# Shifting the state turns by one attention head and reordering the prompt's key compression in a hybrid decoder layer

**Profile.** One profiled execution on the slowest core, in us unless ns is written; L12 is line 12 of the kernel. 1 busy time (PEld: TensorE's weight loads), 2 busy tenths in 40 slices (PEclk: granted clock), 3 DMA queues, 4 the chain that ended last, 5 costly groups with the idle time before them and its releaser, 6 DMA issues.

```text
span 2774.5 us, 30771 instructions
## 1 busy us (share of the span) xinstructions
PE 1927.0 (69%) x11949; PEld 1249.1 (45%) x11949; DVE 1097.0 (40%) x1917; ACT 439.5 (16%) x977; POOL 752.1 (27%) x596
## 2 busy tenths in 40 slices
PE   3799999998877981767658897673665125655663
PEld 1377777867756980656645564111221101210120
DVE  1200002415555188667671007208777860000014
ACT  0100000122244111343320011201221000000011
POOL 1000000000000006444343223337545752222234
PEclk8899999988977995778778999766787557777685
DMA  9969997434024579999999999999999999999997
GB/s 361 349 250 329 331 339 242 152 100 143 1 94 124 183 263 383 412 412 413 411 419 401 419 417 418 412 421 378 382 388 409 377 394 405 401 416 421 421 421 316
DMA packets 286511, 924.41 MB, mean 333 GB/s; under 512 B 22415, under 2 KB 158659, under 8 KB 212187
## 3 DMA queue, kind: packets, MB, share of 16 engines
q0 software_dynamic: 78384, 569.78, 50.3%
q1 hardware_dynamic: 177506, 313.16, 31.7%
q10 hardware_dynamic: 30476, 39.54, 4.0%
HBM read 913.76 MB, written 17.21 MB: 336 GB/s over the span
## 4 chain that ended last, share of the span: by engine, by line
DMA 42%; PE 34%; DVE 10%; POOL 8%; issue 4%; ACT 1%; ACTq 1%; another core or an unknown queue 0%; DVEq 0%; POOLq 0%; PEldq 0%
DMA sb_ring<-in_peer_v_dram,sb_modT 19%; DMA sb_ring<-in_peer_u_dram,sb_dist 16%; PE ps L445 13%; POOL sb_ring L2620 8%; DVE sb_ring L2112 4%; PE ps L214 3%; PE ps L2542 3%; DMA sb_ring<-in_w_ada_dram 2%; DMA sb_ring<-in_cache_sel_kv_dram 2%; PE ps L1865 2%; DMA sb_pT<-in_cache_sel_kv_dram 1%; PE ps L2298 1%; PE ps L785 1%; PE ps L775 1%; PE ps L2269 1%
## 5 line engine op out<-in xcount | busy, mean ns | idle before, releaser
L2112 DVE SCALAR_TENSOR_TENSOR sb_ring<-sb_ring,sb_pT 128x2048 f32<-128x2048 f32 x264 | 603.4, 2295 | 216.2 <-DMA sb_ring<-in_peer_u_dram,sb_dist 196.3
L2620 POOL DMA_INDIRECT sb_ring<-in_peer_u_dram,sb_dist x256 | 436.1, 1704 | 522.4 <-DVE sb_ring L2112 339.1
L2542 PE MATMUL ps<-sb_ring,sb_xT 128*32 128x512 f32 x2048 | 334.8, 748 | 217.0 <-DMA sb_ring<-in_peer_v_dram,sb_modT 213.7
L2620 POOL DMA_INDIRECT sb_ring<-in_peer_v_dram,sb_modT x256 | 255.9, 1000 | 582.3 <-PE ps L2542 560.0
L445 PE MATMUL ps<-sb_hT,sb_ring 128*128 128x264 f32 x1664 | 374.8, 387 | 0.0
L445 PEld LDWEIGHTS ps<-sb_hT,sb_ring 128*128 128x128 f32 x1664 | 314.8, 190 | 66.0 <-issue 13.0
L2542 PEld LDWEIGHTS ps<-sb_ring,sb_xT 128*32 128x32 f32 x2048 | 50.3, 120 | 441.1 <-DMA sb_ring<-in_peer_v_dram,sb_modT 394.2
L2377 PE MATMUL ps<-sb_ident,sb_ring 128*128 128x128 f32 x512 | 104.3, 361 | 139.3 <-DMA sb_ring<-in_cache_cmp_kv_dram 114.7
L1670 PE MATMUL ps<-sb_work,sb_pT 128*64 128x512 f32 x160 | 99.9, 711 | 97.7 <-ACT sb_work L1558 68.6
L2377 PEld LDWEIGHTS ps<-sb_ident,sb_ring 128*128 128x128 f32 x512 | 78.7, 185 | 162.7 <-DMA sb_ring<-in_cache_cmp_kv_dram 131.8
L2431 ACT ACTIVATE sb_pT<-ps 128x256 f32<-128x256 f32 x256 | 127.6, 661 | 100.8 <-PE ps L2377 100.5
(11 more groups left out here) (579 smaller groups left out, 2447.5 us busy)
## 6 DMA issues: line engine op xcount, KB each, us to landing
sb_ring<-in_w_ada_dram SPq DMA_DIRECT2D x48, 2048.0 KB
sb_ring<-in_w_in_dram SPq DMA_DIRECT2D x26, 2048.0 KB
sb_ring<-in_w_out_dram SPq DMA_DIRECT2D x19, 1024.0 KB
sb_ring<-in_peer_wq_dram SPq DMA_DIRECT2D x18, 1024.0 KB
sb_ring<-in_cache_cmp_kv_dram SPq DMA_DIRECT2D x68, 256.0 KB
sb_ring<-in_w_out_dram SPq DMA_DIRECT2D x8, 2048.0 KB
sb_ring<-in_peer_wq_dram SPq DMA_DIRECT2D x8, 2048.0 KB
sb_ring<-in_cache_cmp_kv_dram ACTq DMA_DIRECT2D x60, 256.0 KB
```

The costliest lines, as they stand in the source:

```text
L2112: dve.scalar_tensor_tensor(R3(rows), R3(rows), 1.0, h2r[t] if t < NT else R3(h2w), ALU.mult, ALU.mult, accum_out=(dots if t < NT else dots ...
L2542: mm = pe.matmul(bank(G % 2)[32 * q:32 * q + 32, :], w, rows[:, 512 * q:512 * q + 512], start=j == 0, stop=j == last)
L2620: pool.indirect_dma_start(rbuf[e % NBUF], None, io["peer_u" if kind == "u" else "peer_v"][0], bass.IndirectOffsetOnAxis(index, 0)).then_in ...
```

**Old kernel.**

| what | value |
|---|---|
| median of three runs | 2770.5 us |
| the profiled execution | 2776.18 us, span 2774.5 us |
| TensorE busy | 1927.0 us (69%) |
| VectorE busy | 1097.0 us (40%) |
| ScalarE busy | 439.5 us (16%) |
| GpSimd busy | 752.1 us (27%) |
| DMA in the chain that ended last | 42% |
| from 784 to 812 us: TensorE, VectorE, ScalarE busy | 25.93, 17.90, 14.14 us |
| first head's transposes, output projection's first product | 813.63 us, 900.29 us |

**Computes.**

```python
def compress_blocks(kv, cmp_pe, cmp_w1, cmp_b1, cmp_w2):
    ...
    hid = jax.nn.gelu(jnp.einsum('bnlshd,slde->bnshe', blocks, cmp_w1) + cmp_b1[:, None, :])
    ckv = jnp.einsum('bnshe,sed->bnshd', hid, cmp_w2)
...
    def step(S, xs):
        U_c, W_c, qk_c, qg_c, kd_c, gl_c = xs
        v_new = U_c - jnp.einsum('bhcd,bhde->bhce', W_c, S)
        o_c = jnp.einsum('bhcd,bhde->bhce', qg_c, S) + jnp.einsum('bhcm,bhme->bhce', qk_c, v_new)
        S = S * gl_c[..., None, None] + jnp.einsum('bhcd,bhce->bhde', kd_c, v_new)
        return S, o_c
...
    o, s_new = chunk_gated_delta(q, k, v, g, beta, s0.astype(f32))
    o = rmsnorm(o, gn_w) * jax.nn.silu(heads(z).astype(f32))
...
        q = (hb @ w_q).astype(f32).reshape(PEER_BLOCK, PEER_HEADS, 2, PEER_QDIM // 2)
        s = jnp.einsum('nhpd,pkd->nhpk', q, sub_keys.astype(f32))
```

**Change tried.** VectorE adds the slice of a state turn one head later than ScalarE decays it (`i + 2` for `i + 3`), and TensorE makes a turn's outer products behind the head's transposes and outputs. The compression of the prompt's keys goes ahead of the output norm's products; its small results move from banks 5 and 6 to bank 4. The norm's inverse is split off; its spread goes to banks 6 and 7, behind the scores of the first two heads. ScalarE's decays 1 and 2 move behind the compression and behind the first two exponentials. The weights of the expert queries get a third place in SBUF, loaded at the start of the sampled tokens' attention.

```diff
             s = ring[:, 0:2, 512 * a:512 * a + 512]
             dve.tensor_tensor(s, s, ps[:, 2:4, :], ALU.add).then_inc(sem("outer_added"), 1)
 
-        def dve_o_norm(dve):
+        def dve_o_inverse(dve):
             dve.wait_ge(sem("o_root"), 1)
             dve.reciprocal(oroot, oroot).then_inc(sem("o_inverse"), 1)
+
+        def dve_o_norm(dve):
             o8 = mix3[:, 8:16, :]
             for h in range(HEADS):
                 dve.wait_ge(sem("o_spread"), h + 1)
-                dve.tensor_tensor(o8[:, h, :], o8[:, h, :], bank(h % 2)[:, 0:TC], ALU.mult).then_inc(sem("o_normed"), 1)
+                dve.tensor_tensor(o8[:, h, :], o8[:, h, :], bank(6 + h % 2)[:, 0:TC], ALU.mult).then_inc(sem("o_normed"), 1)
             dve.wait_ge(sem("o_normed"), HEADS)
             dve.wait_ge(sem("z_ready"), 1)
             dve.scalar_tensor_tensor(o8, o8, gnT, pT3[:, B_Z:NBLK, :], ALU.mult, ALU.mult).then_inc(sem("delta_mixed"), 1)
...
             for h in range(HEADS):
                 if h >= 2:
                     pe.wait_ge(sem("o_normed"), h - 1)
-                pe.matmul(bank(h % 2)[:, 0:TC], ident[0:HEADS, h:h + 1].to_broadcast([HEADS, P]), oroot, start=True, stop=True
+                pe.matmul(bank(6 + h % 2)[:, 0:TC], ident[0:HEADS, h:h + 1].to_broadcast([HEADS, P]), oroot, start=True, stop=True
                           ).then_inc(sem("o_spread"), 1)
 
         def act_step(act):
...
 
             for n in range(3):
                 kv_turn(n)
-            pe_outer(pe, 0)
-            pe_o_sums(pe)
-            for n in range(3, 9):
-                kv_turn(n)
-            pe_outer(pe, 1)
-            pe_o_spread(pe)
             pe.wait_ge(sem("cmpk_ready"), 2)
             for s in range(2):
                 full_at(pe, G_W1 + s)
...
                         mm = pe.matmul(bank(4)[32 * g:32 * g + 16, s * P:(s + 1) * P], cmpk[:, (s * CMP + l) * 16:(s * CMP + l + 1) * 16],
                                        ring[:, (G_W1 + s) % RING, l * HD:(l + 1) * HD], start=l4 == 0, stop=l4 == CMP // 4 - 1)
             mm.then_inc(sem("hpart_sum"), 1)
-            pe_outer(pe, 2)
+            for n in range(3, 6):
+                kv_turn(n)
+            pe_outer(pe, 0)
             pe.wait_ge(sem("hpart_moved"), 1)
-            pe.wait_ge(sem("kv_rows"), 9)
             for s in range(2):
-                mm = pe.matmul(bank(5)[:, s * 96:(s + 1) * 96], hpart[:, s * P:(s + 1) * P], fold, start=True, stop=True)
+                mm = pe.matmul(bank(4)[:, 256 + s * 96:256 + (s + 1) * 96], hpart[:, s * P:(s + 1) * P], fold, start=True, stop=True)
             mm.then_inc(sem("hidp_sum"), 1)
+            pe_o_sums(pe)
+            for n in range(6, 9):
+                kv_turn(n)
             pe.wait_ge(sem("hidp_ready"), 2)
             pe.wait_ge(sem("w2b_in"), 16)
-            pe.matmul(bank(6)[:, 0:16], w2b[:, 0:HD], hidp[:, 0:16], start=True, stop=True)
+            pe.matmul(bank(4)[:, 0:16], w2b[:, 0:HD], hidp[:, 0:16], start=True, stop=True)
             for h in range(KVH):
-                mm = pe.matmul(bank(6)[0:NCP, 128 + h * HD:256 + h * HD], hidp[:, 16 + h * NCP:16 + (h + 1) * NCP], w2b[:, HD:2 * HD],
+                mm = pe.matmul(bank(4)[0:NCP, 128 + h * HD:256 + h * HD], hidp[:, 16 + h * NCP:16 + (h + 1) * NCP], w2b[:, HD:2 * HD],
                                start=True, stop=True)
             mm.then_inc(sem("cmpp_sum"), 1)
+            pe_outer(pe, 1)
             pe.wait_ge(sem("cmpp_moved"), 2)
             pe.wait_ge(sem("q_scaled_att"), 1)
-            pe.wait_ge(sem("o_normed"), HEADS)
 
             def scores(i):
                 t, h = divmod(i, HEADS)
...
 
             scores(0)
             scores(1)
+            pe.wait_ge(sem("kv_rows"), 9)
+            pe_o_spread(pe)
+            pe_outer(pe, 2)
+            pe.wait_ge(sem("o_normed"), HEADS)
             for i in range(N_ATT):
                 t = i // HEADS
                 if i + 2 < N_ATT:
                     scores(i + 2)
-                if i + 3 < 8:
-                    pe_outer(pe, i + 3)
                 s = score[i % 3]
                 pe.wait_ge(sem("p_ready"), i + 1)
                 if i >= 1:
...
                 pe.transpose(bank(6)[0:NCP, 0:P], s[:, 512:520], ident[:]).then_inc(sem("pt_T"), 1)
                 if i >= 1:
                     outputs(i - 1)
+                if i + 3 < 8:
+                    pe_outer(pe, i + 3)
             outputs(N_ATT - 1)
 
         def act_kv(act):
...
                 dst = kvr[:, t, 4 * i:4 * i + 4, :] if t < 2 else kvs[:, 4 * i:4 * i + 4, :]
                 act.activation(dst, v3(bank(5 + n % 3), 0, 4, P)[0:rows], ACT.Copy).then_inc(sem("kv_rows"), 1)
 
-            for n in range(3):
+            for n in range(6):
                 kv_rows(n)
-            act_o_root(act)
-            for n in range(3, 9):
-                kv_rows(n)
-            act_decays(act, 1)
-            act_decays(act, 2)
             act.wait_ge(sem("hidp_sum"), 1)
             for s in range(2):
-                act.activation(hidp[:, 16 * s:16 * s + 16], bank(5)[:, 96 * s:96 * s + 16], ACT.Gelu_apprx_tanh,
+                act.activation(hidp[:, 16 * s:16 * s + 16], bank(4)[:, 256 + 96 * s:272 + 96 * s], ACT.Gelu_apprx_tanh,
                                bias=hid_bias[:, s:s + 1]).then_inc(sem("hidp_ready"), 1)
+            act_o_root(act)
+            for n in range(6, 9):
+                kv_rows(n)
             act.wait_ge(sem("cmpp_sum"), 1)
-            act.activation(ckTp, bank(6)[:, 0:16], ACT.Copy).then_inc(sem("cmpp_moved"), 1)
-            act.activation(cvp[0:NCP, :], bank(6)[0:NCP, 128:384], ACT.Copy).then_inc(sem("cmpp_moved"), 1)
+            act.activation(ckTp, bank(4)[:, 0:16], ACT.Copy).then_inc(sem("cmpp_moved"), 1)
+            act.activation(cvp[0:NCP, :], bank(4)[0:NCP, 128:384], ACT.Copy).then_inc(sem("cmpp_moved"), 1)
+            act_decays(act, 1)
 
             def exps(i):
                 t = i // HEADS
...
 
             exps(0)
             exps(1)
+            act_decays(act, 2)
             for i in range(N_ATT):
                 t = i // HEADS
                 act.wait_ge(sem("pt_T"), i + 1)
...
                 dve.tensor_copy(v4(cmpk, s * 512, CMP, KVH, NCP), pT3[:, 8 + 2 * s:10 + 2 * s, 0:T].rearrange("p h (n l) -> p l h n", l=CMP)
                                 ).then_inc(sem("cmpk_ready"), 1)
             dve.wait_ge(sem("att_consts"), 10)
-            dve_vdiag(dve, 1)
-            dve_added(dve, 0)
             dve.tensor_scalar(pT3[:, 0:8, :], pT3[:, 0:8, :], SCALE, None, ALU.mult).then_inc(sem("q_scaled_att"), 1)
-            dve_o_norm(dve)
-            dve_vdiag(dve, 2)
-            dve_added(dve, 1)
+            dve.wait_ge(sem("att_consts"), 10)
             dve.wait_ge(sem("hpart_sum"), 1)
             dve.wait_ge(sem("hpart_clear"), 1)
             for g in range(4):
                 mv = dve.tensor_copy(hpart[32 * g:32 * g + 16, :], bank(4)[32 * g:32 * g + 16, 0:256])
             mv.then_inc(sem("hpart_moved"), 1)
-            dve_vdiag(dve, 3)
-            dve_added(dve, 2)
+            dve_vdiag(dve, 1)
+            dve_added(dve, 0)
+            dve_o_inverse(dve)
+            dve_vdiag(dve, 2)
+            dve_added(dve, 1)
 
             def tops(i):
                 t, h = divmod(i, HEADS)
...
 
             tops(0)
             tops(1)
+            dve_o_norm(dve)
+            dve_vdiag(dve, 3)
             for i in range(N_ATT):
                 t, h = divmod(i, HEADS)
                 nk = P * (t + 1)
...
                 dve.scalar_tensor_tensor(s[:, 512:520], s[:, 512:520], total[:, 0:1], cseen3[:, t, :], ALU.mult, ALU.mult).then_inc(sem("p_ready"), 1)
                 if i + 2 < N_ATT:
                     tops(i + 2)
-                if i + 3 < 8:
-                    dve_added(dve, i + 3)
+                if i + 2 < 8:
+                    dve_added(dve, i + 2)
                 if i + 4 < 8:
                     dve_vdiag(dve, i + 4)
                 if i >= 1:
...
         items_before = lambda j: full_base[j] + 16 * len(range(j, G_OUT, RING))
         wo_slot = lambda m: (G_OUT + m) % RING
         wo_full = lambda m: items_before(wo_slot(m)) + 16 * (m // RING + 1)
-        wq_slot = lambda h: (G_OUT + h % 2) % RING
-        wq_full = lambda h: items_before(wq_slot(h)) + 32 + 16 * (h // 2 + 1)
+        wq_tile = [ring[:, 2, :], ring[:, 3, :], pT[:, 0:SLOT]]
+        wq_sem = [full[2], full[3], sem("rest_in0")]
+        wq_full = lambda h: (items_before(2) + 32, items_before(3) + 32, 0)[h % 3] + 16 * (h // 3 + 1)
 
 
         half_slot = [ring[:, 3, 0:D], ring[:, 3, D:2 * D], third_slot]
...
                     sp.wait_ge(sem("proj_sum"), 8 + 52 + 2 * (m - 3))
                 sp.dma_start(ring[:, wo_slot(m), :].rearrange("p (k n) -> p k n", k=KD), item_src(io["w_out"][0], 256 * m)).then_inc(full[wo_slot(m)], 16)
             for h in range(HEADS):
```

(15 more changed lines are left out.)

**Estimate beforehand.** Between 812 and 856 us a ring of waits, with no engine full, was taken as the bound. A gain of 16 us in five heads less 1 to 2 us lost ahead leaves 14 to 15 us: 2756 us, range 2748 to 2767.

**After the run.** About level: a run takes 0.47% less time than it did.

The kernel after takes 2760.07 us (median of six runs), the kernel before 2772.4 us (also of six); the ratio is 0.9953, with a 95% interval of 0.9936 to 0.9969, or 8.6 to 17.7 us less.

A forecast was written before the change was run, and what follows sets the result against it.

The forecast's parts named there:

- The ring of waits: Heads with state turns, 812 to 856 us: each turn's links wait in one row, 8.82 us a head; no engine full.
- At the slow clock a head costs 4.54 us plus 2.07 us of outer products: Heads with state turns after the change: cost without a turn plus the outer products, about 6.5 us a head.
- TensorE gets the fast clock after two or three heads: Five heads with state turns: fuller TensorE speeds up, 4.8 us a head there; 44.1 us shrink to about 28.
- Ahead of the heads 1 to 2 us are lost: Before the first probabilities: norm's spreads (4.74 us) and product (2.42 us) now stand on VectorE; balance 1 to 2 us lost.
- the hidden wait for the compression: Ahead of the heads: the wait for the key compression's fold, some 4 us, was to be hidden by the new order.
- The third place for the weights of the expert queries: Expert query weights (w_q): changes nothing that sets the end, as VectorE's rankings pace that stage.
- The rest of the kernel only shifts: From the output projection on, everything was to come earlier by the balance of 14 to 15 us.
- The way to no gain: Slow clock in the heads (11 us won), norm's chain delays the first head by 6 to 8 us: 2767 us.
- The outcome held most likely: Whole kernel: faster by over 0.5%, chance 0.52; within 0.5% had 0.42, slower by over 0.5% had 0.06.

**Why the time fell by 12 us, point by point.**

The main cause is the shift of the state turns. Before, each turn of the state went through all the engines in one row (outer products, transposes, copies, exponentials, decay, addition, next diagonal) before the next outer products could start, 8.82 us a head. After, the addition comes one head later and the outer products behind the outputs, and the row is outer products 2.08, scores 1.4, bias and maxima 1.4, addition 1.23 us and handovers: 6.24 us a head. The five heads with state turns take 30.84 instead of 42.59 us. With the shift alone on the kernel before, the same five heads take the same 30.84 us and the kernel 2758.41 us against 2773.41; with the shift alone undone they take 42.58 us and the kernel 2770.53 us.

- **The ring of waits sets the stage, and the shift shortens it.** Right, but the reason given was too narrow: it named only the decay taken off the path. With only the addition moved the decay is off the path too, and a head still costs 8.64 us, because transposes and outputs fill the same row; with only the outer products moved it costs 7.89 us. The full gain needs both moves.
- **At the slow clock a head costs 4.54 us plus 2.07 us of outer products, about 6.5 us.** It is 6.24 us, and that the sum came so near is partly luck. The 4.54 us were taken from heads behind the state turns, whose scores are 0.85 us longer than those of the first five heads; and the sum left out the wait of the outer products for VectorE's addition, 0.47 us a head. TensorE's own work in a head with a state turn is 5.77 us, and the row of waits, not that work, makes the 6.24.
- **TensorE gets the fast clock after two or three heads, and a head then costs 4.8 us.** This is the term that was mis-sized: 44.1 us were to shrink to about 28, a gain of 16 us, and the gain was 11.75 us. The granted clock stayed at 0.50, the 1.2 GHz level, through all five heads, with TensorE busy 27.26 of 30.84 us and idle 1.70 us in the first head and 0.47 us in each of the other four, ahead of the outer products. So the five heads took 30.84 for 28 us. Another 1.5 us were never there to win: 44.1 us are five times 8.82, but the five heads took 42.59 us before, as the fifth, which no further turn follows, took 7.30. The price of a head at the fast level was near: with extra products on TensorE the last of the five heads, mostly at the fast level, took 4.69 us. What failed is the forecast that the fuller engine would reach that level by itself. Filling its gaps did not secure it either: with the extra products TensorE was busy for 16 us on end, from 820 to 836 us, at the slow level. Why the clock stayed slow is open. The Trainium skill, "TensorE: Matmul & The Clock Gate", section Part 1, says that the throttled state is the default and that activity releases it. The trace agrees with it in part: the clock rose near 854 us, after heads in which TensorE had no idle time (13.62 busy of 13.62 us), but it was slow through all of these.
- **Ahead of the heads 1 to 2 us are lost.** About right, though the stretch went from 33.25 to 32.94 us. The shift by itself takes 0.7 us off it (32.58 us with the shift alone), and the reordering costs 0.4 us on top of the shift and 2.1 us without it (35.36 for 33.25 us). One reading behind the forecast was wrong: the norm's eight spreads did not run beside the compression but stood ahead of it in the chain, from 793.83 to 798.40 us, so only the product of 2.42 us was new there. Spreads and product now hold VectorE from 797.03 to 806.09 us, at a granted clock of 0.50 and with the first head waiting. Against that stands, beside the hidden wait for the compression, something not foreseen: the norm's 16 sums take 3.73 instead of 5.76 us, at a granted clock of 1.00 instead of 0.64. They now follow the compression's 128 products, during which the clock rose.
- **The third place for the weights of the expert queries changes nothing at the end.** The trace agrees: from the output projection to the first ranking both kernels take 78.91 us, and from there to VectorE's first product with a gathered row 76.08 and 75.90 us. The place was not tried by itself.
- **The rest of the kernel only shifts.** Nearly so. Behind the state turns 1.7 us are given back (45.77 for 44.07 us): the fast level came at 866 us before the change and at 854 us after it, 10 and 16 us behind the last head with a state turn, so more heads without one ran at the slow level. In the profiled executions the start and the end of the kernel differ by 5.7 and 4.8 us besides, in stretches that both kernels share or that no row ties to the change.
- **The way to no gain: the clock stays slow (11 us won in the heads), and the norm's chain delays the first head by 6 to 8 us.** The first half is what happened, with 11.75 us won. The delay did not come: the stretch ahead of the first head is 0.3 us shorter.

The measured 2760 us lies 4 us above the 2756 that were forecast, but 1.9 us of that is the kernel before, which took 2772.4 us where the forecast started from 2770.5. The gain was put at 14.5 us and is 12.3 us, with 8.6 to 17.7 us as its interval, so the times alone do not show the miss. The touched stretch does: it is 10.4 us shorter, with 11.75 us won in the five heads where 16 were forecast. The outcome held most likely, faster by over 0.5%, is not shown: the measured gain is 0.47%, its interval 0.31 to 0.64%.

**What to carry to other kernels.**

When several engines hand one state round, write down the row from one update to the next and give each link a place where it runs beside other work; moving one link alone can put another into its place at nearly the same price (8.64 us instead of 8.82), while two moves together gave 2.6 us a head. Take the 4.54 us of a neighbouring head as a term only after comparing its shapes with those of the head to be priced. Price TensorE's part at the clock that the stage has, and do not count on a faster one because the engine gets fuller: neither 27.26 busy of 30.84 us nor, with extra products, 22.16 of 22.98 us kept the fast level here. Judge a change of 0.4% by the stretch it touches: two executions differ by as much in code that nobody changed.

**What was not expected of the hardware.**

TensorE, busy 27.26 of 30.84 us, stayed at the slow level throughout, and three more heads without any idle time (13.62 of 13.62 us) ran at it too. Behind the same five heads the fast level came after 16 us, and with the shift alone, where these heads took the same 30.84 us, after 6 us. With extra products that leave it busy 22.16 of 22.98 us, the clock changed its level back and forth (mean 0.65): outer products of the same shape took 1.13, 2.01, 2.01 and 1.06 us in neighbouring heads. Sixteen sums of the norm took 5.76 us at a granted clock of 0.64 and 3.73 us at 1.00, by the order of the work ahead of them.
